# The triangular inverse of a gated DeltaNet layer: 64x64 products or 32x32 diagonal blocks in its levels

### Which function is being tuned?

```python
a_mat = jnp.where(strict, jnp.einsum('bnhid,bnhjd->bnhij', kb, kc) * gamma, 0.0)
eye = jnp.eye(CHUNK, dtype=jnp.float32)
t_mat = jax.lax.linalg.triangular_solve(eye + a_mat, jnp.broadcast_to(eye, a_mat.shape),
                                        left_side=True, lower=True)
u = jnp.einsum('bnhij,bnhjd->bnhid', t_mat, vb)
w = jnp.einsum('bnhij,bnhjd->bnhid', t_mat, kb * jnp.exp(decay)[..., None])
```

### What does the change do?

The levels of width 1 to 16 lie within the 32x32 diagonal blocks of each 64x64 matrix. For them `blocks` takes the place of `tri`: 32 matmuls of 32x32 by 32 columns, on four diagonal corners of the array in turn. T (`Tc`), its transpose (`TTc`, `T0c`) and y (`Yc`) hold only the diagonal blocks, 256 columns instead of 512. The last level is the one block off the diagonal: `across` has 16 matmuls of 32x32 by 32 columns. The masks are half as wide and are made later, by GpSimd, at the part `iq_tr`; waits for a free bank stay only at levels 1 and 5.

```diff
-        gU, Ym = ([at(f"{x}{ch}", [P, BANK], 156 + 10 * ch) for ch in range(2)] for x in ("gU", "Ym"))
-        dM, Tm = ([at(f"{x}{ch}", [P, BANK], 158 + 10 * ch) for ch in range(2)] for x in ("dM", "Tm"))
+        gU, dM = ([at(f"{x}{ch}", [P, BANK], kb + 10 * ch) for ch in range(2)] for x, kb in (("gU", 156), ("dM", 158)))
+        Yc, T0c, Tc, TTc = ([at(f"{x}{ch}", [P, 8 * HALF], 156 + i + 10 * ch) for ch in range(2)]
+                            for i, x in enumerate(("Yc", "T0c", "Tc", "TTc")))
...
-        def lev_bits(s):
-            return mask_of(Lev[:, s * CHUNK:(s + 1) * CHUNK].bitcast(I32))
+        def v8h(ap):
+            return ap.rearrange("p (u c) -> p u c", c=HALF)
+
+        def lev_cols(i):
+
+            return Lev[:, i * HALF:(i + 1) * HALF]
+
+        def lev_bits(i):
+            return bc(lev_cols(i).bitcast(I32).unsqueeze(1), [P, 8, HALF])
+
+        LEV_EVEN, LEV_ODD, LEV_TOP, LEV_I = 4, 5, 6, 7
...
+            def level_masks():
+                pool.wait_ge(n_lo, 2 * TT)
+                step(pool.memset(Lev[:, :], 0.0))
+                for q in range(4):
+                    rows = slice(HALF * q, HALF * (q + 1))
+                    step(pool.tensor_copy(lev_cols(LEV_I)[rows], ident[rows, rows]))
+                    if q % 2 == 0:
+                        step(pool.memset(lev_cols(LEV_TOP)[rows], 1.0))
+                    for s in range(5):
                         w = 1 << s
-                        low_ = w if 0 < s < 5 else 0
-                        lev = Lev[rows, s * CHUNK:(s + 1) * CHUNK].rearrange("p (b c) -> p b c", c=2 * w)[:, :, w - low_:2 * w - low_]
-                        nb = CHUNK // (2 * w)
+                        low_ = w if s else 0
+                        i = s - 1 if s else (LEV_EVEN, LEV_ODD)[q % 2]
+                        lev = lev_cols(i)[rows].rearrange("p (b c) -> p b c", c=2 * w)[:, :, w - low_:2 * w - low_]
+                        nb = HALF // (2 * w)
                         step(pool.memset(lev, 1.0))
                         select(lev, [[-2 * w, nb], [0, w]], -low_, 1)
                         select(lev, [[2 * w, nb], [0, w]], low_ + w - 1, -1)
-                step(pool.iota(negdist[:, :], pattern=[[-1, SEQ]], base=SEQ - P, channel_multiplier=1,
-                               allow_small_or_imprecise_dtypes=True))
                 pool.drain().then_inc(consts, 1)
...
                 if r == 0:
+                    step(pool.tensor_copy(v8h(T0c[ch][:, :]), bc(lev_cols(LEV_I).unsqueeze(1), [P, 8, HALF])))
...
-            def tri(bank, lhs, rhs):
+            def blocks(bank, lhs, rhs, per_unit=HALF):
 
                 for ul in range(8):
-                    c = slice(ul * CHUNK, (ul + 1) * CHUNK)
+                    c = slice(ul * HALF, (ul + 1) * HALF)
+                    for q in range(4):
+                        r = slice(HALF * q, HALF * (q + 1))
+                        c0 = ul * per_unit + (HALF * (q % 2) if per_unit == CHUNK else 0)
+                        mm = pe.matmul(ps[r, bank, c], lhs[r, c0:c0 + HALF], rhs[r, c], start=True, stop=True)
+                return mm
+
+            def across(bank, to, lhs, rhs, lhs_unit, rhs_unit):
+
+                for ul in range(8):
+                    c = slice(ul * HALF, (ul + 1) * HALF)
+                    cl, cr = ((ul + 1) * n - HALF for n in (lhs_unit, rhs_unit))
                     for par in range(2):
-                        r = slice(CHUNK * par, CHUNK * par + CHUNK)
-                        mm = pe.matmul(ps[r, bank, c], lhs[r, c], rhs[r, c], start=True, stop=True)
+                        r, ro = (slice(CHUNK * par + HALF * h, CHUNK * par + HALF * (h + 1)) for h in (1 - to, to))
+                        mm = pe.matmul(ps[ro, bank, c], lhs[r, cl:cl + HALF], rhs[r, cr:cr + HALF], start=True, stop=True)
                 return mm
 
             def prep(b, part):
                         mm.then_inc(p0_out[ch], 1)
                 elif part[0] == "y":
                     s = int(part[1])
-                    p0_free(b, part)
+                    if s in (1, 5):
+                        p0_free(b, part)
                     if s == 1:
                         pe.wait_ge(g_T[ch], 5 * r + 1)
                     else:
                         pe.wait_ge(p1_read[ch], P1_NO[b, f"z{s - 1}"])
-                    tri(b0, Am[ch][:, :], Tm[ch][:, :]).then_inc(p0_out[ch], 1)
+                    if s < 5:
+                        mm = blocks(b0, Am[ch], Tc[ch], CHUNK)
+                    else:
+                        mm = across(b0, 1, Am[ch], Tc[ch], CHUNK, HALF)
+                    mm.then_inc(p0_out[ch], 1)
                 elif part[0] == "z":
                     s = int(part[1])
-                    p1_free(b, part)
+                    if s in (1, 5):
+                        p1_free(b, part)
                     pe.wait_ge(p0_read[ch], P0_NO[b, f"y{s}"])
-                    pe.wait_ge(g_T0[ch], r + 1)
                     if s > 1:
                         pe.wait_ge(g_T[ch], 5 * r + s)
                     if s < 5:
-                        mm = tri(b1, TTm[b][:, :], Ym[ch][:, :])
+                        mm = blocks(b1, (TTc if s > 1 else T0c)[ch], Yc[ch])
                     else:
-                        mm = tri(b1, Ym[ch][:, :], TTm[b][:, :])
+                        mm = across(b1, 0, Yc[ch], TTm[b], HALF, CHUNK)
                     mm.then_inc(p1_out[ch], 1)
...
-                    copy(Ym[ch][:, :], ps[:, b0, :]).then_inc(p0_read[ch], 1)
+                    copy(Yc[ch][:, :], ps[:, b0, 0:8 * HALF]).then_inc(p0_read[ch], 1)
...
+                    if b == 0:
+                        dve.wait_ge(consts, 3)
                     dve.wait_ge(p1_read[ch], P1_NO[b, "g"])
-                    clink(dve.tensor_tensor(v8(Ym[ch][:, :]), v8(Am[ch][:, :]), mask_of(Lev[:, 0:CHUNK]), ALU.mult))
-                    dve.tensor_tensor(v8(TTm[b][:, :]), mask_of(I64[:, :]), v8(Ym[ch][:, :]), ALU.add).then_inc(g_T0[ch], 1)
+                    t0 = v8h(T0c[ch][:, :])
+                    clink(dve.copy_predicated(t0, lev_bits(LEV_EVEN), v8(Am[ch][:, :])[:, :, 0:HALF]))
+                    dve.copy_predicated(t0, lev_bits(LEV_ODD), v8(Am[ch][:, :])[:, :, HALF:CHUNK]).then_inc(g_T0[ch], 1)
                     dve.wait_ge(g_T0[ch], r + 1)
-                    dve.transpose(Tm[ch][:, :], TTm[b][:, :]).then_inc(g_T[ch], 1)
+                    dve.transpose(Tc[ch][:, :], T0c[ch][:, :]).then_inc(g_T[ch], 1)
                     if b == 3:
                         dve.wait_ge(p0_out[ch], P0_NO[b, "qk"])
                         half = slice(BANK // 2, BANK)
                 elif part[0] == "z":
                     s = int(part[1])
                     dve.wait_ge(p1_out[ch], P1_NO[b, part])
+                    new = v8h(ps[:, b1, 0:8 * HALF])
+                    right, left = (v8(TTm[b][:, :])[:, :, c:c + HALF] for c in (HALF, 0))
                     if s < 5:
                         if s == 1:
                             dve.wait_ge(g_T[ch], 5 * r + 1)
-                        dve.copy_predicated(v8(Tm[ch][:, :]), lev_bits(s), v8(ps[:, b1, :])).then_inc(p1_read[ch], 1)
+                        dve.copy_predicated(v8h(Tc[ch][:, :]), lev_bits(s - 1), new).then_inc(p1_read[ch], 1)
                         dve.wait_ge(p1_read[ch], P1_NO[b, part])
-                        dve.transpose(TTm[b][:, :], Tm[ch][:, :]).then_inc(g_T[ch], 1)
+                        dve.transpose(right if s == 4 else v8h(TTc[ch][:, :]), v8h(Tc[ch][:, :])).then_inc(g_T[ch], 1)
+                        if s == 4:
+
+                            dve.wait_ge(g_T[ch], 5 * r + 5)
+                            clink(dve.tensor_scalar(left, right, Lev[:, LEV_TOP * HALF:LEV_TOP * HALF + 1], None, ALU.mult))
                     else:
-                        dve.wait_ge(g_T[ch], 5 * r + 5)
-                        dve.copy_predicated(v8(TTm[b][:, :]), lev_bits(5), v8(ps[:, b1, :])).then_inc(p1_read[ch], 1)
+                        dve.copy_predicated(right, lev_bits(LEV_TOP), new).then_inc(p1_read[ch], 1)
```

More of the change, by code:

```diff
@@ L23 @@
 CHUNK = 64
+HALF = CHUNK // 2
 NCHUNK = SEQ // CHUNK
@@ L435, in build_layer @@
         I64 = small("I64", CHUNK)
-        Lev = small("Lev", 6 * CHUNK)
+        Lev = small("Lev", 8 * HALF)
         half_ones = small("half_ones", 2 * P)
@@ L797, in more_constants @@
                 pool.memset(half_ones[:, :], 0.0)
-                pool.memset(Lev[:, :], 0.0)
                 pool.memset(Mblk[:, :], 1.0)
@@ L809, in more_constants @@
                     for dst, src in ((Us, Ublk), (I64, ident)):
-                        pool.tensor_copy(dst[rows, :], src[rows, r:r + CHUNK])
-                    for s in range(6):
+                        step(pool.tensor_copy(dst[rows, :], src[rows, r:r + CHUNK]))
+                step(pool.iota(negdist[:, :], pattern=[[-1, SEQ]], base=SEQ - P, channel_multiplier=1,
+                               allow_small_or_imprecise_dtypes=True))
```

(12 more changed lines are left out.)

### What does the profiler show before the change?

How to read it: one execution, slowest core, us unless ns; L and a number is a source line. 1 busy time by engine, 2 the same in 40 slices (tenths; PEclk the granted TensorE clock), 3 DMA queues, 4 the chain that set the end, 5 groups by cost and what they waited for, 6 DMA issues and landing times.

```text
span 593.1 us, 11399 instructions; the slowest of 8 cores (588.9 to 593.1 us)
## 1 busy us (share of the span) xinstructions
PE 566.3 (95%) x4718; PEld 468.6 (79%) x4718; DVE 399.5 (67%) x613; ACT 350.3 (59%) x543; POOL 49.0 (8%) x86
## 2 busy tenths in 40 slices
PE   8999999899999999999979999979988989999997
PEld 6898887699998888777869887866666778888885
DVE  4963727783254668888778755665555867999984
ACT  6853655667887886513573232234445768988772
POOL 8400000000002002500000001012100000000000
PEclk9999989999999999999998999999999999999999
DMA  8952311027456112221540732030070998999991
GB/s 241 295 158 81 104 36 36 1 65 242 122 150 204 35 40 81 60 72 38 128 157 2 250 108 75 12 133 1 9 276 1 272 335 312 301 335 335 311 340 49
DMA packets 22963, 86.06 MB, mean 145 GB/s; under 512 B 2764, under 2 KB 3839, under 8 KB 22272
## 3 DMA queue, kind: packets, MB, share of 16 engines
q1 hardware_dynamic: 22912, 85.34, 45.2%
HBM read 79.56 MB, written 5.77 MB: 144 GB/s over the span
## 4 chain that ended last, share of the span: by engine, by line
PE 75%; DVE 10%; ACT 6%; DMA 5%; issue 4%; SPq 0%; POOL 0%; POOLq 0%; ACTq 0%; DVEq 0%
PE ps L872 18%; PE ps L874 17%; PE ps L873 17%; PE ps L1116 5%; DMA WR<-weights 5%; DVE WS L1780 3%; PE ps L1239 2%; PE ps L1014 2%; PE ps L1204 2%; ACT WS L1451 2%; PE ps L1181 1%; PE ps L897 1%; PE ps L1264 1%; PE ps L1056 1%; PE ps L1195 1%
## 5 line engine op out<-in xcount | busy, mean ns | idle before, releaser
L1780 DVE TENSOR_TENSOR WS<-WR,WS 128x1024 fp32r<-128x1024 f32 (+1 forms) x127 | 152.2, 1224 | 70.9 <-ACT WS L1451 67.5
L1451 ACT ACTIVATE WS<-WR 128x1024 fp32r<-128x1024 f32 (+1 forms) x127 | 131.6, 1054 | 56.8 <-PE ps L874 48.0
L872 PE MATMUL ps<-WS,HS 128*128 128x256 f32 (+1 forms) x288 | 87.2, 303 | 1.2 <-ACT relu L1550 0.7
L873 PE MATMUL ps<-WS,HS 128*128 128x256 f32 (+1 forms) x288 | 85.6, 297 | 0.0
L874 PE MATMUL ps<-WS,HS 128*128 128x256 f32 (+1 forms) x288 | 85.5, 297 | 0.0
L872 PE MATMUL ps<-HS,WS 128*128 128x512 f32 (+2 forms) x176 | 68.5, 389 | 0.0
L874 PE MATMUL ps<-HS,WS 128*128 128x512 f32 (+2 forms) x176 | 65.8, 374 | 0.0
L873 PE MATMUL ps<-HS,WS 128*128 128x512 f32 (+2 forms) x176 | 65.8, 374 | 0.0
L872 PEld LDWEIGHTS ps<-WS,HS 128*128 128x128 f32 x288 | 55.7, 193 | 4.1 <-DVE WS L1780 1.2
L874 PEld LDWEIGHTS ps<-WS,HS 128*128 128x128 f32 x288 | 55.7, 193 | 1.3
L873 PEld LDWEIGHTS ps<-WS,HS 128*128 128x128 f32 x288 | 55.7, 193 | 1.2
(11 more groups left out here) (343 smaller groups left out, 1073.2 us busy)
## 6 DMA issues: line engine op xcount, KB each, us to landing
WR<-weights SPq DMA_DIRECT2D x126, 512.0 KB, 11.3
X<-xw SPq DMA_DIRECT2D x8, 512.0 KB, 10.5
kd_spill<-kD SPq DMA_DIRECT2D x1, 2048.0 KB, 12.5
vd_spill<-vD SPq DMA_DIRECT2D x1, 2048.0 KB, 9.6
kD<-kd_spill SPq DMA_DIRECT2D x1, 2048.0 KB, 14.7
vD<-vd_spill SPq DMA_DIRECT2D x1, 2048.0 KB, 9.5
M_in<-mem SPq DMA_DIRECT2D x2, 512.0 KB, 6.0
mem_spill<-M_in SPq DMA_DIRECT2D x1, 1024.0 KB, 9.5
```

Of the source, the lines that this page charges most:

```text
L872: pe.matmul(acc, lhs[1], rhs[0], start=start, stop=False, skip_group_check=True)
L873: pe.matmul(acc, lhs[0], rhs[1], start=False, stop=False, skip_group_check=True)
L1451: return act.activation(dst, src, ACT.Copy, **kw)
L1780: dve.tensor_tensor(s[:, 1, 0:cols], WR[raw_slot(n)][:, 0:cols], s[:, 0, 0:cols].bitcast(F32), ALU.subtract).then_inc(lo_made, 1)
```

### How long did it take before?

| | us |
|---|---|
| time, median of three runs | 594.11 |
| the three runs | 593.62, 594.11, 616.48 |
| span of the profiled execution, slowest core (core 5) | 593.1 |
| spans of the eight cores | 588.9 to 593.1 |
| TensorE (PE) busy in it | 566.3 (95%) |
| weight loads (PEld) busy | 468.6 (79%) |
| VectorE (DVE) busy | 399.5 (67%) |
| ScalarE (ACT) busy | 350.3 (59%) |
| GpSimd (POOL) busy | 49.0 (8%) |
| TensorE's share of the chain that ended last | 75% |

### Did it help?

The changed kernel takes 587.51 us (median of 4 runs, 586.22 to 588.63). In some executions of any of these kernels a few cores spend long at a lower clock; comparisons here use the executions without that, and cores whose clock stayed near 1, both called undisturbed. The forecast was 616 us.

The account below looks back on a forecast made before the run. TensorE was taken as the limit between 250 and 400 us: 594.1 us, plus 29 for more records, minus 7 of idle time returned by shorter copies, gave 616 us. The range was 578 to 623 us.

Parts of the forecast that it names:

- TensorE limits the levels: Between 250 and 400 us TensorE's costs or savings move the end almost one to one; it was idle 7 us.
- a small matmul record is paid by its count: In the inverse's calls, 32 more records at 28.6 ns each cost 0.92 us a call, 29 us over 32 calls.
- 8 column record: Records of 8 columns over 24 rows cost 28.6 ns, against 29.5 ns for 64 columns, taken as speaking for price by count.
- the two products of the last level keep their price: In the inverse, the two last products keep 32 records a call; the 29 us is counted over the 32 other calls.
- the shorter copies would give back all 7 us of TensorE's idle time: VectorE's and ScalarE's copies on half the columns shorten each level's chain by some 0.6 us, returning all 7 us.
- low side: Four 32-row corners run at once, about 10 ns a record, 0.65 us a call; 32 calls save 13 us, kernel 579 us.
- The chance of 0.48 for slower: Chance that the kernel becomes slower by over 2%; faster by over 2% had 0.33, within 2% 0.19.

### Why was the prediction wrong?

- **That TensorE limits the levels, so that what it saves or costs there moves the end: held, but not one to one.** With ScalarE's copies and VectorE's masked copies and transpositions at half their width but TensorE untouched, the kernel took 593.71 us (594.06 before). With the changed kernel's calls slowed to 1.11 us by giving two corners in turn rather than four, it took 593.47 us. But TensorE's records of the levels became 15.6 us shorter and the kernel about 7 us.

- **That a small matmul record is paid by its count, 28.6 ns each: this step failed, and with it the sign.** The inverse is made by 40 calls, each the product of one block; the change doubled the records of 32 of them from 32 to 64. The forecast took the 32 more records a call at 28.6 ns, so that a call would grow by 0.92 us, 29 us in all. It shrank, from 1.15 to 0.75 us, with twice the records. The main cause of the measured gain is that matmuls on different 32x32 corners overlap: with the same instructions in another order, a record costs 27 ns when its neighbours share its corner, 14.6 ns with two corners in turn, 8.9 ns with four. So 28.6 ns is near the price on one corner; the step failed in taking it to hold for four in turn, with which the 32 calls are busy 24.4 us in place of 36.3 us. The page "TensorE: Matmul & The Clock Gate" of the Trainium skill says, under "Part 3: Packing small matmuls — row/col tiling", that matmuls on different tiles run at the same time, with starts about 4 ns apart; the trace agrees in kind, with 8.9 ns. The same page, under "Wait — 56ns, not 53.3ns?", puts a floor of about 25 ns from start to start under any matmul; that fits the 27 ns of neighbours on one corner, and by the 8.9 ns does not hold for neighbours on four.

- **Why the 8 column record misled.** The transposition of a small matrix, 64 records of 8 columns at 28.6 ns, was read as "as dear as 64 columns, so priced by count". But its weights are 64 columns wide, as in the levels, and it takes the same 24 rows each time, with two halves of the output partitions in turn. The change made the weights narrower as well as the moving columns, and took four corners with rows of their own. The row could not tell the three apart; which of them sets its 28.6 ns was not run.

- **That the two products of the last level keep their price: too dear.** They keep 32 records a call, but these also went to 32 columns, on two corners in turn. Their 256 records are busy 5.4 us, 0.68 us a call in place of 1.13 us, which is 3.6 us less over 8 calls.

- **That the shorter copies would give back all 7 us of TensorE's idle time: the wrong way.** With the copies shorter and TensorE's calls as before, idle time fell from 7.1 to 6.1 us a core (mean of eight). In the changed kernel idle time within the levels rose by 5.5 us on core 1: TensorE's records of the levels are 15.6 us shorter (29.8 in place of 45.4), the stretch of the levels 8.4 us. The rest, 1.6 us, went to TensorE's other records, which took longer. The biggest new piece of idle time is holes, put down to "issue", in which TensorE waited for nothing that the trace shows, often in the middle of a call:

```profile
335.77 0.72 PE L1139 MATMUL ps<-Yc,T0c 32*32 32x32 f32 x62
...
336.35 0.29 PE L1139 MATMUL ps<-Tc,Am 32*32 32x32 f32 x13
...
337.75 0.62 PE L1139 MATMUL ps<-Tc,Am 32*32 32x32 f32 x49 [1.11 <-issue]
...
338.30 0.50 PE L894 MATMUL ps<-WS,MT 128*128 128x512 f32 x1
...
341.17 0.50 PE L894 MATMUL ps<-WS,MT 128*128 128x512 f32 x1
...
342.85 0.39 PE L895 MATMUL ps<-WS,MT 128*128 128x512 f32 x1 [1.18 <-issue]
```

TensorE had issued 15 of the 64 records of a second call that stood right behind the first (13 of them in the second row), then nothing for 1.11 us, then the other 49. These holes are 2.9 to 7.9 us a core after the change, 3.11 us on core 1, and at most 0.54 us on any core before. The chain of waits goes through this one:

```profile
336.64 1.11 issue
```

They go away when the same instructions are issued at a third of the pace (neighbours on one corner, at most 0.31 us a core), nearly so at 14.6 ns a record (0 to 1.7 us), and wholly when half as many instructions are issued (no hole on any core). So they come with many instructions in a short time, each record bringing a weight load and a matmul, which is one instruction per 4.4 ns. That the engine ran out of fetched instructions is the reading that fits. The DMA queue that brings instructions had, before and after (transfers, MB, share of the span):

```profile
q8 instruction: 37, 0.61, 0.4%
```

```profile
q8 instruction: 45, 0.74, 0.5%
```

TensorE has 2048 instructions more (1024 matmuls and as many weight loads), and there are 8 more transfers of 16 KB, one per 256. In the changed kernel all 38 holes of the levels, over the eight cores, end 1.1 to 1.6 us after such a transfer landed, though the transfers are some 6 us apart; the hole of 1.11 us above ends 1.50 us after one. That TensorE waited for its instructions is thus well supported, though no run changed the fetching alone. The page "Runtime: NRT & Kernel Launch" of the Trainium skill says, under "Instruction fetch mechanics", that instructions arrive in blocks of 256 and that dispatch is slower than their arrival; the transfers agree with the 256, the slow variants with the rest, the four-corner calls do not.

  The holes cost less than their length. With half the instructions (64 columns a matmul, half of the products left out) there was no hole, TensorE's records of the levels were 3.6 us shorter still, and the kernel took 584.49 us in place of 587.51 us; but idle time in the levels stayed, at a mean of 12.1 us a core against 11.9 us, and consisted of waits for VectorE and ScalarE. The idle time goes with TensorE's own work in the levels: a mean of 3.7 us a core with one corner at a time, 6.3 us with two in turn, 11.9 us with four, 12.1 us with 64 columns a matmul. So the reading that fits is that shorter calls cover less of the chain of copies between the products, and that the holes only took the place of such waits.

- **That a core's gain is the kernel's gain, which the forecast took without saying: missed.** The kernel's time is that of the slowest core. Mean over the undisturbed runs (18 before, 4 after) of the quickest, the mean and the slowest core: before 589.0, 590.4 and 592.5 us; after 578.7, 582.2 and 585.8 us. The quickest core gained 10.3 us, the slowest 6.7 us. The cores of the changed kernel whose mean granted clock was 0.997 took 580.2 us (7 cores), those at 0.985 took 585.5 us (3 cores). Core 3 of the changed kernel, in stretches of 4 us (busy us of PE, PEld, DVE, ACT, POOL; then the granted clock):

```profile
288.00:292.00 4.00, 2.01 (x75) 1.70 (x73) 3.93 (x7) 0.79 (x2) 0.00 (x0) 0.96 0.97 254
292.00:296.00 4.00, 3.41 (x52) 3.19 (x56) 2.94 (x4) 3.03 (x5) 0.00 (x0) 0.50 0.52 206
296.00:300.00 4.00, 4.00 (x118) 3.75 (x110) 3.26 (x7) 1.22 (x4) 0.00 (x0) 0.68 0.67 233
300.00:304.00 4.00, 4.00 (x93) 3.79 (x92) 0.52 (x1) 3.99 (x7) 0.00 (x0) 1.00 0.41 164
```

TensorE was busy only 2.01 of 4 us, and in the next stretch its clock was 0.50, the lower of its two levels (1.2 GHz), then 0.68. The kernel before has such a spell too, at 308 us after 1.28 busy us of 4, one between 250 and 396 us on each of the eight cores; cores 0 and 3 of the changed kernel have two or more. Holes are not needed for them: the kernel without holes, with 64 columns a matmul, has two cores at a clock of 0.981 and 0.982 that took 584 us and six at 0.994 or more that took 576 to 578 us. Nor does more idle time explain them: the run with two corners in turn idles 6.3 us in the levels, less than the 7.1 us before, and has such spells too, with cores at 0.988. What sets them stays open.

- **The range.** The measured time lies between 578 and 623 us only because the range spans two opposite mechanisms. Its low side was four corners truly at once, about 10 ns a record, 0.65 us a call, 579 us. That was what TensorE did: 8.9 ns and 0.75 us. Its figures do not fit each other, as 64 records at 10 ns and one record's own 0.22 us make 0.85 us a call, and 0.65 us would take 7 ns a record. The time that went with it was 8.5 us too short, although the last level gave 3.6 us that it did not count: idle time rose where it took some back, and the clock of the slowest core was not counted. The chance of 0.48 for slower was the part furthest off.

### What carries over to other kernels?

Price small matmuls by which part of the array their neighbours use: the same 64 records of 32x32 by 32 columns took 1.91, 1.11 or 0.75 us by their order alone. A row of small records bounds a new shape only if rows, weight columns, moving columns and neighbours are the same in it. When a change makes TensorE issue far more instructions in a burst, look for idle time put down to issue in the middle of a call, but do not count it as time to be won: without it the waits for VectorE and ScalarE grew by as much. Read the gain from the slowest core, not from the busy time.

### What was not expected of the hardware?

- Overlap of float32 records by corners: 27, 14.6 and 8.9 ns from record to record with one, two and four 32x32 corners in turn, all writing one bank; with 64 moving columns and four corners 14 ns.
- Holes of 0.2 to 4.0 us in TensorE's work at about 4.4 ns an instruction, none at half the instructions a call; each of the 38 ended 1.1 to 1.6 us after a transfer of 16 KB on the instruction queue landed.
- TensorE's granted clock fell to 0.50 for spells, of 3.4 to 10.2 us in the changed kernel. In one execution of it cores 0 and 3 had 17.0 us of it after the start and cores 1, 2, 4 and 6 had 3.4 us, and the slowest core took 6.2 us more than the quickest.
